# Five changes of order and one of engine in a decoder layer on eight cores of Trainium2

## The chip, the cores and the metric

The kernel runs on the 8 NeuronCores of one Trainium2 chip. Each core computes 128 of the 1024 rows of the output by itself; no core waits for another. The metric is the device time of the slowest core, in microseconds (us). A core has the matrix engine (TensorE; PE in the profile, and PEld for its weight loads), VectorE (DVE), ScalarE (ACT), GpSimd (POOL) and SyncE (SP), which here issues the loads. Each takes its instructions in order; they meet through semaphores only.

## The reference

A hybrid decoder layer in float32, on x of 1024 x 1024 (cut to what matters here):

```
h = rms_norm(x, g1);  proj = h @ w_in
r_q, r_k, r_v, r_g, n_q, kc, vc, ks, vs, kw, vw, n_g, m_g = split(proj)
ret = silu(r_g) * group_norm(retention(r_q, r_k, r_v))     # 8 heads, 64 wide keys
nsa = nsa_attention(n_q, kc, vc, ks, vs, kw, vw, n_g)      # 16 heads: compressed,
                                                           # selected, window branch
mix = (sigmoid(m_a) * ret + sigmoid(m_b) * nsa) @ w_out
x = x + rms_norm(mix, g2)
u, v = split(rms_norm(x, g3) @ w_ffn_in)
x = x + rms_norm((silu(u) * v) @ w_ffn_out, g4)
x = x + sigmoid(rms(x) @ w_ple_gate) * (p @ w_ple)
```

The compressed branch passes its keys and values through a small MLP with a GELU; each branch of the attention has a softmax with an exponential.

## The kernel before, in words

**Products.** Every large product is made with three matmuls (`mm3`, L315 to L317): each operand is split in a high part (ScalarE rounds it into the matmul type) and a low part (the rest, by a subtraction on VectorE), and high x high, high x low and low x high are added in PSUM. So each operand passes through ScalarE and then VectorE before PE may use it.

**The weight stream.** All weights are cut in 147 units of up to 128 x 1024 (two contraction tiles of 512 columns). `WeightStream.load` issues a unit's load on SyncE when the unit that had its slot has been split; `split_high` (L296) and `split_low` (L304) make the two parts into four pairs of buffers, so the high part of unit u waits until unit u - 4 has been used. Every engine's program calls them by hand between its other work: `split_high(act, u + PAIRS)` means "up to this unit", and the place of the call is the place in that engine's queue. Slots grow from 5 to some 20 as memory comes free.

**Stages.** `NormAndKeySums` makes the rows' rstd, the retention keys of seven past tiles (`kz`, weighted with the decay, two buffers in turn; `kz_hi`, `kz_lo`) and their sums with x. VectorE makes `kz` of tile t from PSUM (L538), ScalarE `kz_hi` (L481), and VectorE `kz_lo` (L517, in `key_low`) behind the next tile's `kz`. x tiles are split as well (`x_split`, two buffers); the first two are ready early, the third stands behind the keys on both engines. `OwnRetention` projects the core's own rows (`rv0`, `rv1`, `rq`, `nq0`, `nq1`, `nq2`, four units each); after `nq0`, ScalarE copies the turned keys and queries out of PSUM (L671, `kq_out`) and VectorE spreads the queries (L700); the scores (L759) come behind `nq1`. `KeysAndValues` projects values and keys; in its last part ScalarE runs two GELUs, splits the window keys (L937), loads the exponential's table by a dummy exponential (L939), and splits compressed keys (L942), queries (L947) and select keys (L948). `Attention` runs eight pairs of heads in an order written out by hand (`PE_ROUND` and others). `Tail` has the output projection, a norm (`N1`), the FFN, a norm (`N2`) and the gate.

**The two norms** (class `Norm`). ScalarE squares y in two halves, GpSimd makes rstd, VectorE multiplies (`product`) and adds to x in parts (`add`, L1556), PE turns each part (`turn`, L1575), ScalarE and VectorE split it (`t_hi`; `make_low`, L1567 for N1, L1564 for N2), and the following product (`u0` after N1, `pg0` after N2) needs only the parts that its unit reads. N1 has parts of 1, 1, 2 and 4 tiles, all turned ahead of the first product; N2 has 2, 2 and 4, and the last is turned behind the third tile's product. `square_x` squares the new x for the next rstd. Eight matmuls that nothing reads (L1803) stand ahead of N1.

## Time and profile before

| | |
|---|---|
| median of 3 runs | 505.61 us (504.97 to 506.7) |
| the profiled execution | 505.12 us |
| its span on the slowest core (5) | 503.3 us |
| spans of the cores | 499.8 to 503.3 us |
| PE, DVE, ACT, POOL busy on core 5 | 486.2 (97%), 355.7 (71%), 315.5 (63%), 52.1 (10%) us |

The profile is of one execution. The span runs from the first to the last instruction of a core; the execution's time has about 1.8 us more around it. A core's granted clock is 1.0 at TensorE's full speed (2.4 GHz) and 0.5 at the lower level (1.2 GHz). Where a row says `[0.83 <-DVE w_lo L304]`, the engine was idle for 0.83 us before it and the named instruction ended the wait; "issue" means that the profile shows no releaser.

### The profile page before, as it was taken

How to read it: one execution, taken by the hardware profiler on the slowest of the kernel's cores; microseconds unless marked ns; L12 is line 12 of the kernel's file. 1: busy time of each engine (PE TensorE's matmuls, PEld its weight loads, DVE VectorE, ACT ScalarE, POOL GpSimd, SP SyncE). 2: the span in 40 equal slices, each digit the busy share in tenths (PEclk: the TensorE clock that was granted, in tenths of full speed). 3: DMA queues.
4: the chain of work that ended last, by engine and by line, in shares of the span. 5: the costliest groups of instructions: out<-in, count | busy, mean ns of one | idle time of the engine just before them, and what ended most of it. 6: DMA issues, size and time to landing. Idle time of an engine off the chain costs nothing.

```text
span 503.3 us, 7077 instructions; the slowest of 8 cores (499.8 to 503.3 us)
## 1 busy us (share of the span) xinstructions
PE 486.2 (97%) x2592; PEld 412.4 (82%) x2592; DVE 355.7 (71%) x529; ACT 315.5 (63%) x490; POOL 52.1 (10%) x70
## 2 busy tenths in 40 slices
PE   8999999999899999999899999999998999999996
PEld 7888788898699888998688888888876878888865
DVE  2813843357853654233799999999989889999986
ACT  4762652346734400124898898878877788787865
POOL 0003000300021000000621511411101000000010
PEclk9999999999999999999999999999998999999999
DMA  6996000597992511021523433936319999999961
GB/s 196 338 333 185 3 0 1 157 265 209 283 266 95 158 42 43 1 72 42 174 86 117 128 125 116 302 138 210 125 61 284 346 346 320 335 332 346 314 241 43
DMA packets 27811, 90.35 MB, mean 179 GB/s; under 512 B 3872, under 2 KB 4512, under 8 KB 27680
## 3 DMA queue, kind: packets, MB, share of 16 engines
q1 hardware_dynamic: 27632, 89.88, 56.2%
q8 instruction: 21, 0.34, 0.3%
q14 instruction: 14, 0.11, 0.1%
q10 hardware_dynamic: 144, 0.00, 0.0%
HBM read 89.35 MB, written 0.52 MB: 179 GB/s over the span
## 4 chain that ended last, share of the span: by engine, by line
PE 75%; DVE 13%; ACT 7%; issue 4%; POOL 0%; DVEq 0%; ACTq 0%; POOLq 0%
PE ps L315 21%; PE ps L316 21%; PE ps L317 21%; DVE w_lo L304 4%; PE ps L1420 3%; ACT w_hi L296 2%; DVE probs_t_lo L1355 2%; DVE probs L1342 2%; PE ps L1432 2%; PE ps L1433 2%; PE ps L1084 1%; PE ps L557 1%; DVE probs L1350 1%; ACT probs_t_hi L1302 1%; DVE kz L538 1%
## 5 line engine op out<-in xcount | busy, mean ns | idle before, releaser
L304 DVE TENSOR_TENSOR w_lo<-stage,w_hi 128x1024 fp32r<-128x1024 f32 (+2 forms) x147 | 176.8, 1229 | 28.9 <-ACT w_hi L296 26.3
L296 ACT ACTIVATE w_hi<-stage 128x1024 fp32r<-128x1024 f32 (+2 forms) x147 | 149.9, 1039 | 70.8 <-PE ps L317 57.4
L315 PE MATMUL ps<-w_hi,h_hi 128*128 128x512 f32 (+2 forms) x152 | 55.8, 367 | 1.7 <-DVE w_lo L304 1.7
L316 PE MATMUL ps<-w_lo,h_hi 128*128 128x512 f32 (+2 forms) x152 | 55.2, 363 | 0.0
L317 PE MATMUL ps<-w_hi,h_lo 128*128 128x512 f32 (+2 forms) x152 | 55.1, 362 | 0.0
L315 PE MATMUL ps<-w_hi,own_t_hi 128*128 128x512 f32 (+1 forms) x128 | 49.7, 388 | 2.4 <-DVE own_t_lo L1564 1.3
L316 PE MATMUL ps<-w_lo,own_t_hi 128*128 128x512 f32 (+1 forms) x128 | 48.9, 382 | 0.0
L317 PE MATMUL ps<-w_hi,own_t_lo 128*128 128x512 f32 (+1 forms) x128 | 48.8, 381 | 0.0
L1302 ACT ACTIVATE probs_t_hi<-ps 128x512 fp32r<-128x512 f32 x56 | 32.5, 594 | 14.7 <-PE ps L1433 10.0
L1355 DVE TENSOR_TENSOR probs_t_lo<-ps,probs_t_hi 128x512 fp32r<-128x512 f32 x56 | 37.1, 684 | 1.5 <-ACT probs_t_hi L1302 1.3
L315 PE MATMUL ps<-h_hi,w_hi 128*128 128x512 f32 (+2 forms) x104 | 37.6, 362 | 0.0
L1290 ACT ACTIVATE probs<-probs,least 128x640 f32<-128x640 f32 (+2 forms) x48 | 36.8, 770 | 1.3 <-DVE least L1342 1.3
L316 PE MATMUL ps<-h_lo,w_hi 128*128 128x512 f32 (+2 forms) x104 | 37.5, 360 | 0.0
L317 PE MATMUL ps<-h_hi,w_lo 128*128 128x512 f32 (+2 forms) x104 | 37.5, 360 | 0.0
L1420 PE MATMUL ps<-ident,probs 128*128 128x128 f32 x224 | 32.6, 273 | 2.6 <-DVE probs_t_lo L1355 2.4
L315 PEld LDWEIGHTS ps<-w_hi,h_hi 128*128 128x128 f32 x152 | 28.6, 188 | 6.2 <-DVE w_lo L304 2.6
L317 PEld LDWEIGHTS ps<-w_hi,h_lo 128*128 128x128 f32 x152 | 28.6, 188 | 4.4
L315 PEld LDWEIGHTS ps<-w_hi,own_t_hi 128*128 128x128 f32 x128 | 24.5, 191 | 9.1 <-issue 2.2
L316 PEld LDWEIGHTS ps<-w_lo,h_hi 128*128 128x128 f32 x152 | 28.7, 188 | 3.6
L1420 PEld LDWEIGHTS ps<-ident,probs 128*128 128x128 f32 x224 | 25.6, 140 | 5.9 <-issue 3.2
L512 DVE TENSOR_TENSOR x_split_lo<-x_rows,x_split_hi 128x512 fp32r<-128x512 f32 x14 | 9.6, 691 | 27.4 <-ACT x_split_hi L458 27.4
L317 PEld LDWEIGHTS ps<-w_hi,own_t_lo 128*128 128x128 f32 x128 | 24.5, 191 | 4.6
(231 smaller groups left out, 996.7 us busy)
## 6 DMA issues: line engine op xcount, KB each, us to landing
stage<-in_weights SPq DMA_DIRECT2D x139, 512.0 KB, 14.3
x_rows<-in_x SPq DMA_DIRECT2D x8, 512.0 KB, 14.0
x_turned<-in_x_t SPq DMA_DIRECT2D x7, 512.0 KB, 11.7
stage<-in_weights SPq DMA_DIRECT2D x4, 304.0 KB, 4.1
w1k<-in_w_k SPq DMA_DIRECT2D x1, 1152.0 KB, 9.8
stage<-in_weights SPq DMA_DIRECT2D x2, 384.0 KB, 7.7
x_turned<-in_x_t SPq DMA_DIRECT2D x2, 256.0 KB, 4.3
stage<-in_weights SPq DMA_DIRECT2D x2, 256.0 KB, 6.0
```

Source lines behind the costliest of these rows:

```text
L296: self.nc.scalar.activation(self.hi[u % self.PAIRS][:, 0:self.U.width(u)], self.stage(u), ACT.Copy)\
L304: self.nc.vector.tensor_tensor(self.lo[u % self.PAIRS][:, 0:w], self.stage(u), self.hi[u % self.PAIRS][:, 0:w].bitcast(F32), ALU.subtract)\
L315: nc.tensor.matmul(out, a[0], b[0], start=start, stop=False)
L316: nc.tensor.matmul(out, a[0], b[1], start=False, stop=False)
L317: return nc.tensor.matmul(out, a[1], b[0], start=False, stop=stop)
L1290: m = nc.scalar.activation(e[:, hh, a:a + size], e[:, hh, a:a + size], ACT.Exp, bias=self.least[:, slot, b, hh:hh + 1], scale=-1.0, accum_ ...
L1302: nc.scalar.activation(self.t_hi[:, i % 2, :], K.ps[:, 4 + i % 2, :], ACT.Copy).then_inc(self.high, 1)
L1342: m = nc.vector.tensor_tensor_reduce(e[:, hh, a:a + size], src, d[:], SLOPE[2 * pair + hh], 3e38, ALU.add, ALU.min, self.least[:, slot, b, ...
L1355: nc.vector.tensor_tensor(self.t_lo[:, i % 2, :], K.ps[:, 4 + i % 2, :], self.t_hi[:, i % 2, :].bitcast(F32), ALU.subtract)\
L1420: m = nc.tensor.transpose(K.ps[:, 4 + i % 2, col:col + P], self.E[pair % 2][:, hh, a:a + P], K.ident[:])
L1432: nc.tensor.matmul(self.O, v, self.t_hi[:, i % 2, cols], start=(n == 0 and c == 0), stop=False)
L1433: m = nc.tensor.matmul(self.O, v, self.t_lo[:, i % 2, cols], start=False, stop=(n == NBATCH - 1 and c == 1))
```

## The change

Six edits:

1. `kz_lo` of past tiles 1, 3 and 5 is made by GpSimd, behind its other work of this stage, with a semaphore of its own; VectorE makes those of 0, 2, 4 and 6. Who reads `kz` or `kz_lo` waits for the right one of the two.
2. The copies of the turned keys and queries (ScalarE) and the spread (VectorE) move from behind `nq0` to behind the first weight split of `nq1`.
3. The dummy exponential moves from behind the window key splits to behind the second GELU.
4. N1's last part of four tiles becomes two parts of two. Three parts are turned ahead of `u0`; the last two are turned behind the products of tile 1. VectorE adds both ahead of the third low part.
5. N2's three parts are all turned ahead of `pg0`, and VectorE adds all three ahead of the first low part. The low part of the third weight unit of `pg0` stands behind the last low part of x.
6. ScalarE makes the high part of `pg0`'s fourth weight unit ahead of N2's `square_x` instead of behind it.

```diff
--- before.py
+++ after.py
@@ -348,8 +348,9 @@
         pe.wait_ge(S.low_made, u + 1)
         for i, k in enumerate(tiles):
             m = mm3(K.nc, out, (x_hi(k), x_lo(k)), S.pair(u, slice(i * n, (i + 1) * n)), k == 0, k == last)
-            if norm is not None and norm.nth and k == norm.parts[0].stop:
-                norm.turn(pe, 2)
+            if norm is not None and k == 1:
+                for n in range(3, len(norm.parts)):
+                    norm.turn(pe, n)
         m.then_inc(S.used, 1)
         if u - units_of(S, name)[0] in after:
             after[u - units_of(S, name)[0]]()
@@ -396,6 +397,7 @@
         self.weighted, self.hi_out, self.lo_out = sem("decay_weighted"), sem("hi_out"), sem("lo_out")
         self.row_turned, K.row_out = sem("row_turned"), sem("row_out")
         self.keyed, self.decayed, self.kz_high, self.kz_low = sem("rk_keyed"), sem("rk_decayed"), sem("rk_high"), sem("rk_low")
+        self.kz_low_odd = sem("rk_low_by_gpsimd")
         self.own_out, self.x_high, self.x_low = sem("rk_own_out"), sem("x_high"), sem("x_low")
         K.x_used, K.s_high, K.s_low = sem("x_used"), sem("sum_high"), sem("sum_low")
         self.u0, self.u1 = units_of(K.S, "rk")
@@ -436,6 +438,10 @@
         nc.gpsimd.tensor_tensor(zeta, zeta, self.square_inv[:, 0:PAST].unsqueeze(2).to_broadcast([P, PAST, RH]), ALU.mult)\
             .then_inc(self.weighted, 1)
         nc.gpsimd.tensor_scalar(K.half_rstd[:], K.rstd[:, PAST:NT], 0.5, None, ALU.mult).then_inc(self.weighted, 1)
+        for t in range(1, PAST, 2):
+            pool.wait_ge(self.kz_high, t + 1)
+            nc.gpsimd.tensor_tensor(self.kz_lo[:, t, :], self.kz[:, t % 2, :], self.kz_hi[:, t, :].bitcast(F32), ALU.subtract)\
+                .then_inc(self.kz_low_odd, 1)
 
     def scalar(self, act):
         nc, K, S = self.nc, self.K, self.K.S
@@ -517,6 +523,9 @@
             nc.vector.tensor_tensor(self.kz_lo[:, t, :], self.kz[:, t % 2, :], self.kz_hi[:, t, :].bitcast(F32), ALU.subtract)\
                 .then_inc(self.kz_low, 1)
 
+        def key_free(t):
+            above_zero(dve, self.kz_low_odd if t % 2 else self.kz_low, t // 2)
+
         def sum_low(half):
             for j in range(HB):
                 k = HB * half + j
@@ -534,10 +543,10 @@
         dve.wait_ge(self.weighted, 2)
         for t in range(PAST):
             dve.wait_ge(self.keyed, t + 1)
-            above_zero(dve, self.kz_low, t - 1)
+            key_free(t)
             nc.vector.tensor_tensor(by_head(self.kz[:, t % 2, :]), by_head(K.ps[:, t, :]),
                                     zeta[:, t, :].unsqueeze(2).to_broadcast([P, RH, RDK]), ALU.mult).then_inc(self.decayed, 1)
-            if t:
+            if t % 2:
                 key_low(t - 1)
         key_low(PAST - 1)
         for n in range(self.SLOTS, PAST + self.SLOTS):
@@ -577,7 +586,9 @@
             for t in range(PAST):
                 n = PAST * half + t
                 pe.wait_ge(self.x_low, n + 1)
-                pe.wait_ge(self.kz_low, t + 1)
+                pe.wait_ge(self.kz_low, t // 2 + 1)
+                if t:
+                    pe.wait_ge(self.kz_low_odd, (t + 1) // 2)
                 for j in range(HB):
                     cols = slice(j * P, (j + 1) * P)
                     m = mm3(nc, K.ps[:, HB * half + j, :], (self.x_hi[:, n % self.SLOTS, cols], self.x_lo[:, n % self.SLOTS, cols]),
@@ -655,6 +666,10 @@
             a, b = units_of(S, name)
             for u in range(a, b):
                 S.split_high(act, u + S.PAIRS)
+                if name == "nq1" and u == a:
+                    act.wait_ge(self.turned, 2)
+                    for dst, bank in ((self.k_t, self.KT_BANK), (self.q_t, self.QT_BANK)):
+                        nc.scalar.activation(flat(dst[:]), K.ps[:, bank, :], ACT.Copy).then_inc(self.kq_out, 1)
             act.wait_ge(S.used, b)
             if name in ("rv0", "rv1"):
                 ch = int(name[-1])
@@ -665,10 +680,6 @@
                 c = QUERIES.index(name)
                 nc.scalar.activation(K.nq[:, c * HALF:(c + 1) * HALF], K.ps[:, self.NQ_BANK[c], :], ACT.Copy, scale=own)\
                     .then_inc(K.nq_out, 1)
-            if name == "nq0":
-                act.wait_ge(self.turned, 2)
-                for dst, bank in ((self.k_t, self.KT_BANK), (self.q_t, self.QT_BANK)):
-                    nc.scalar.activation(flat(dst[:]), K.ps[:, bank, :], ACT.Copy).then_inc(self.kq_out, 1)
 
     def scalar_late(self, act):
         nc, K = self.nc, self.K
@@ -683,6 +694,12 @@
             a, b = units_of(S, name)
             for u in range(a, b):
                 S.split_low(dve, u + S.PAIRS)
+                if name == "nq1" and u == a:
+                    dve.wait_ge(self.kq_out, 2)
+                    q_turned = K.ps[:, self.QT_BANK, :].rearrange("p (a n) -> p a n", a=RP)
+                    for e in range(2):
+                        rows = slice(e * RDK, (e + 1) * RDK)
+                        nc.vector.tensor_copy(self.q_spread[rows, :, e, :], q_turned[rows]).then_inc(self.spread, 1)
             if name in ("rv0", "rv1"):
                 ch = int(name[-1])
                 dve.wait_ge(self.zeroed, 2)
@@ -692,12 +709,6 @@
                         rows, cols = slice(e * RDK, (e + 1) * RDK), slice(e * RDV, (e + 1) * RDV)
                         nc.vector.tensor_copy(self.state[rows, 2 * ch + pp, cols], K.ps[rows, self.STATE_BANK[ch][pp], cols])\
                             .then_inc(self.state_out, 1)
-            if name == "nq0":
-                dve.wait_ge(self.kq_out, 2)
-                q_turned = K.ps[:, self.QT_BANK, :].rearrange("p (a n) -> p a n", a=RP)
-                for e in range(2):
-                    rows = slice(e * RDK, (e + 1) * RDK)
-                    nc.vector.tensor_copy(self.q_spread[rows, :, e, :], q_turned[rows]).then_inc(self.spread, 1)
             if name == "nq1":
                 dve.wait_ge(self.landed, AFTER_X + 16)
                 for half in range(2):
@@ -932,11 +943,12 @@
             hidden, active, rows = ((self.hid_k, self.gk, DK), (self.hid_v, self.gv, DV))[g]
             nc.scalar.activation(active[:], hidden[:, :, 0:NCMP], ACT.Gelu_apprx_tanh, bias=self.bias[0:rows, g:g + 1])\
                 .then_inc(self.active, 1)
+            if g == NG - 1:
+                nc.scalar.activation(K.one_exp[:], K.gain_pre[:, 0:1], ACT.Exp, scale=0.0)
             for h in range(2):
                 act.wait_ge(self.kw_out, 2 * g + h + 1)
                 nc.scalar.activation(K.kw_hi[:, g, self.KW_COLS[h]], self.kw[:, g, self.KW_COLS[h]], ACT.Copy).then_inc(self.kw_high, 1)
 
-        nc.scalar.activation(K.one_exp[:], K.gain_pre[:, 0:1], ACT.Exp, scale=0.0)
         act.wait_ge(self.zeroed, 3)
         act.wait_ge(self.mapped, 1)
         nc.scalar.activation(K.kw_hi[:, :, self.cmp_cols], self.out_k.rearrange("p (g n) -> p g n", g=NG), ACT.Copy).then_inc(self.high, 1)
@@ -1578,14 +1590,14 @@
     def tensor(self, pe, tiles):
 
         if tiles[0] == 0:
-            for n in range(len(self.parts) - self.nth):
+            for n in range(3):
                 self.turn(pe, n)
         pe.wait_ge(self.low, self.done + 1 + sum(tiles[-1] >= part.stop for part in self.parts))
 
 
 class Tail:
-    H_BANK = (6, 5, 3, 7)
-    MIX_TURNED, FFN_TURNED = [slice(0, 1), slice(1, 2), slice(2, 4), slice(4, 8)], [slice(0, 2), slice(2, 4), slice(4, 8)]
+    H_BANK = (6, 5, 3, 7, 4)
+    MIX_TURNED, FFN_TURNED = [slice(0, 1), slice(1, 2), slice(2, 4), slice(4, 6), slice(6, 8)], [slice(0, 2), slice(2, 4), slice(4, 8)]
     U_BANK, V_BANK, A_BANK, F_BANK = (0, 1), (2, 3), (4, 5), (6, 7)
     LAST = [slice(0, HALF), slice(HALF, HALF + HALF // 2), slice(HALF + HALF // 2, DM)]
     X_BANK, G_BANK, E_BANK = (0, 3, 1), (2, 3, 6), (4, 5)
@@ -1712,6 +1724,7 @@
         self.N2.square_y(act, 1)
         high(act, self.end("ple1") + S.PAIRS - 1)
         self.N2.scalar(act)
+        high(act, self.end("ple1") + S.PAIRS)
         self.N2.square_x(act)
         for name in ("ple0", "ple1", "pg0", "pg1", "pg2"):
             self.split(high, act, name)
@@ -1736,9 +1749,11 @@
         self.N1.make_low(dve, 0)
         self.N1.make_low(dve, 1)
         self.N1.add(dve, 3)
+        self.N1.add(dve, 4)
         self.N1.make_low(dve, 2)
         low(dve, out_end - 1 + S.PAIRS)
         self.N1.make_low(dve, 3)
+        self.N1.make_low(dve, 4)
         rstd = self.N1.rstd[:, 1:2]
 
         def hidden(i):
@@ -1775,11 +1790,10 @@
         self.N2.product(dve, 1)
         self.N2.add(dve, 0)
         self.N2.add(dve, 1)
+        self.N2.add(dve, 2)
         self.N2.make_low(dve, 0)
         self.N2.make_low(dve, 1)
         low(dve, self.end("ple0") - 1 + S.PAIRS)
-        self.N2.add(dve, 2)
-        low(dve, self.end("ple0") + S.PAIRS)
         self.N2.make_low(dve, 2)
         for name in ("ple0", "ple1", "pg0", "pg1", "pg2"):
             self.split(low, dve, name)
```

## Rows read from the trace of the kernel before

**Rows 1.** Cores: span and mean granted clock of PE

```profile
core 2: 501.7 us, clock 0.999
...
core 5: 503.3 us, clock 0.996
```

**Rows 2.** Waits of PE on core 5: total, times, longest

```profile
PE ps L315 <- DVE w_lo L304: 2.7, 3, 1.3
...
PE ps L1575 <- DVE x_own L1556: 1.5, 2, 1.0
```

**Rows 3.** Timeline of the key tiles: start, duration, what, [idle before <-releaser]

```profile
49.38 0.69 DVE L538 TENSOR_TENSOR kz<-ps,consts 128x512 f32<-128x512 f32 x1
...
50.10 0.63 ACT L481 ACTIVATE kz_hi<-kz 128x512 fp32r<-128x512 f32 x1 [0.94 <-DVE kz L538]
...
57.44 0.69 DVE L512 TENSOR_TENSOR x_split_lo<-x_rows,x_split_hi 128x512 fp32r<-128x512 f32 x1 [0.40 <-ACT x_split_hi L458]
...
58.19 0.50 PE L315 MATMUL ps<-kz_hi,x_split_hi 128*128 128x512 f32 x1 [0.89 <-DVE x_split_lo L512]
```

**Rows 4.** GpSimd by form (mean ns after the comma), then timeline 277 to 285

```profile
L888 POOL TENSOR_TENSOR ks_split_lo<-ks,ks_split_hi 96x1024 fp32r<-96x1024 f32 x2 | 4.8, 2394 | 84.5 <-ACT ks_split_hi L948 84.5
...
278.39 2.41 POOL L1255 TENSOR_TENSOR gn_row<-gn_row,rg_raw 128x1024 f32<-128x1024 f32 x1
...
279.87 2.01 DVE L304 TENSOR_TENSOR w_lo<-stage,w_hi 128x1024 fp32r<-128x1024 f32 x1
```

**Rows 5.** Timeline at the turned queries: ScalarE, VectorE, PE

```profile
129.68 2.02 ACT L296 ACTIVATE w_hi<-stage 128x1024 fp32r<-128x1024 f32 x2
...
134.31 1.06 ACT L296 ACTIVATE w_hi<-stage 128x1024 fp32r<-128x1024 f32 x1 [0.84 <-DMA stage<-in_weights]
...
129.84 1.41 DVE L700 COPY rq_spread<-ps 64x512 f32<-64x512 f32 x2 [0.32 <-ACT rq_t L671]
...
137.86 2.62 DVE L304 TENSOR_TENSOR w_lo<-stage,w_hi 128x1024 fp32r<-128x1024 f32 x3
...
132.56 0.50 PE L315 MATMUL ps<-w_hi,h_hi 128*128 128x512 f32 x1 [1.33 <-DVE w_lo L304]
```

**Rows 6.** Timeline at the exponential table

```profile
233.46 0.87 ACT L937 ACTIVATE kw_hi<-kw 96x320 fp32r<-96x320 f32 x2 [7.14 <-DVE kw L996]
...
234.34 1.28 ACT L939 ACT_TABLE_LOAD   x1
...
236.42 0.47 PE L315 MATMUL ps<-w_hi,own_hi 128*128 128x512 f32 x1 [0.83 <-issue]
...
240.90 0.47 PE L315 MATMUL ps<-kw_hi,nq_split_hi 96*128 96x512 f32 x1 [0.31 <-DVE least L1342]
```

**Rows 7.** Timeline at the first norm; then busy us by engine, PEclk, DMA, GB/s

```profile
384.42 0.62 DVE L1567 SCALAR_TENSOR_TENSOR own_t_lo<-ps,gain_ffn,own_t_hi 128x128 fp32r<-128x128 f32 x2 [0.16 <-ACT own_t_hi L1524]
...
385.75 0.66 PE L1575 MATMUL ps<-ident,x_own 128*128 128x128 f32 x4 [1.00 <-DVE x_own L1556]
...
388.66 1.22 DVE L304 TENSOR_TENSOR w_lo<-stage,w_hi 128x1024 fp32r<-128x1024 f32 x1
...
387.00:388.00 1.00, 1.00 (x4) 0.79 (x3) 0.72 (x3) 0.59 (x3) 0.00 (x0) 0.50 0.87 328
```

**Rows 8.** Timeline at the second norm

```profile
485.38 0.50 PE L315 MATMUL ps<-w_hi,own_t_hi 128*128 128x512 f32 x1 [0.54 <-DVE own_t_lo L1564]
...
485.63 1.22 DVE L304 TENSOR_TENSOR w_lo<-stage,w_hi 128x1024 fp32r<-128x1024 f32 x1
...
489.77 0.50 PE L315 MATMUL ps<-w_hi,own_t_hi 128*128 128x512 f32 x1 [0.72 <-DVE own_t_lo L1564]
...
489.93 3.89 ACT L296 ACTIVATE w_hi<-stage 128x1024 fp32r<-128x1024 f32 x4
...
492.38 0.47 PE L315 MATMUL ps<-w_hi,own_t_hi 128*128 128x512 f32 x1 [0.95 <-DVE w_lo L304]
```

**Rows 9.** Waits on core 1 between 470 and 480 us

```profile
ACT w_hi L296 <- DMA stage<-in_weights: 0.7, 1, 0.7
```

## The prediction

> **What bounds the kernel now.** I read the spans of the cores first, then the waits of the matrix engine (PE), then the timeline around each wait that the change touches. PE is busy for 97% of the span, so the time is PE's work plus its few gaps, and an edit pays only what it takes out of a gap. Core 5 ends last, and its mean clock of 0.996 is below core 2's 0.999 [rows 1]: the reader is to see that some of the 1.6 us between the two is clock, not waiting. PE's waits are short and few, and the two longest lines, 2.7 us for weight low parts and 1.5 us for the norm's sum `x_own`, lie at places that the change touches [rows 2]. The timelines show five places. Elsewhere PE runs on without a wait, so time won early should reach the end, provided that the weights in HBM follow.
>
> **Part 1, the routing key tiles (near 50 us).** Per tile, VectorE makes `kz` (0.69 us), ScalarE its high part (0.63), VectorE its low part; seven tiles follow each other at 1.39 us, VectorE's two operations. PE is behind this, busy, until it needs the third x tile, whose split stands at the end of both queues: it waits 0.89 us, to 58.19 [rows 3]. The change gives the low parts of tiles 1, 3 and 5 to GpSimd; `kz` 3 and 5 must then wait for GpSimd, since there are two `kz` slots. No row shows this GpSimd operation. The nearest is the same subtraction on 96x1024, 2.394 us [rows 4]; half the elements give 1.20, I take 1.25. The new cycle from `kz` 3 to `kz` 5 is 0.69 + 0.63 + 1.25 + about 0.2 of handovers = 2.77 us, against 2 x 1.39 = 2.78: nothing is won there. Only the start is better: `kz` 3 needs no low part of tile 2 ahead of it and comes at 50.6, where 49.38 + 1.39 = 50.77 stood; `kz` 6 comes about 0.2 earlier. Behind it stand high part 6, the own keys' copy and the x split, then PE: 0.2 gained. Bounds: if GpSimd takes 1.10, it wins 0.4; if it takes as long as on twice the elements (2.41 [rows 4]), two of them are on the path, 2 x 1.16 lost.
>
> The rows also show the two engines shutting each other out: a weight low part from 279.87 took 2.01 us, where 1.22 is usual [rows 8]; it began while GpSimd multiplied `gn_row`, which ended at 280.80, and 280.80 + 1.1 is about its end [rows 4]. In my schedule the GpSimd operations (49.2 to 50.5, 52.0 to 53.3, 54.8 to 56.0) fall between VectorE's low parts, which are over at 49.3 and 51.9 and start again at 53.9 and 56.1, so this costs nothing. A collision would cost one low part (0.69) each on the path, at most 1.4 for two.
> The Trainium skill, "SBUF — State Buffer", section "SBUF: two separate sides", has the rule: a VectorE operation with two SBUF inputs and a GpSimd operation exclude each other for a whole instruction. It speaks against moving such work to GpSimd, and the trace agrees; by the rule's worst case this part would be a loss of 1.2 instead of a gain of 0.2.
>
> **Part 2, the turned queries (near 130 us).** After `nq0`, ScalarE copies the turned keys and queries, and VectorE spreads the queries (129.84 to 131.25), ahead of the next unit's low part; PE waits for that 1.33 us, to 132.56 [rows 5]. The change lets one more unit through first. The high part of that unit started at 129.68 directly behind the two copies, with no wait for a load [rows 5], so its weights were in by then. The two copies, some 0.5 us each (0.63 for an operation of that width [rows 3], overlapped), put its earliest start at 128.7; I take the middle, 129.1: high part to 130.2, low part to 131.4, PE at 131.45, 1.1 us early. The copies end at 131.2 and the spread, in the queue behind the low part, runs 131.45 to 132.86; the score products wait for it until 132.9, some 0.05 us, and the unit behind it has its low part at 134.1, before PE asks. So 1.1 is won here. Part of it is late next: the high part at 134.31 waited for its load [rows 5], whose issue no edit makes earlier, and after it VectorE has the decay products and then the low part that starts at 137.86 and ends at 139.1. PE reached that unit only after 6 products, the eight score products (about 1.5) and 18 products more, 0.23 apart: 132.56 + 1.5 + 1.5 + 4.3 = 139.9. It can come at most 0.75 earlier. I take 0.75; bounds 0.3 and 1.1.
>
> **Part 3, the exponential table (near 235 us).** The table load, 1.28 us, stands between the last window key high part and the compressed keys' high part, and PE waits 0.83 to 236.42 and, behind the query splits and the first bias, again to 240.90 [rows 6]. The change puts it behind the second GELU, where ScalarE idles for 7.14 us waiting for the window keys [rows 6]: cover enough for 1.28, and without it the load would only move back to where it was. Everything that ScalarE does next comes 1.4 earlier (load and the small activation). PE gains 0.83 at the first place (236.42 - 0.83 = 235.59 is where its turns end), and by the second, which hangs on ScalarE and VectorE, 1.3 in all: the rest of 1.4 is PE's own work between the two. GpSimd's subtraction of the select keys moves with them. I take 1.3; bounds 0.8 and 1.4. No load is issued at a new time by this.
>
> **Part 4, the first norm (near 385 us).** The last part's sum and its four turns stood before the first product: PE waited 1.00 us to 385.75, and the four turns put the first product at 386.16. The change starts them when two low parts are there, 384.42 + 0.62 [rows 7], so at 385.1, and turns the rest behind two tiles. The same eight low operations and eight turns remain, and one more start of a sum costs VectorE about 0.1, for which it has the 0.28 us that it used to wait for ScalarE behind. But VectorE's low part of the fourth unit ends at 389.9 either way (388.66 + 1.22 [rows 7]). PE would be there at 389.75 (385.1, four turns of 0.13 and 18 products at 0.23); now, at full clock, it would come at 386.16 + 4.2 = 390.4. So on such a core only 0.5 is won.
> Core 5 is not at full clock: it shows 0.50 at 387 [rows 7], and four products in that microsecond. Before it, PE had waited 1.5 us in two pieces around eight short turns [rows 2]. This is what core 5's 0.996 is, and the 1.6 us to core 2 [rows 1]. With the change the first wait, 0.5, stays, and of the second, which began at 384.75, 0.35 is left before products come. Core 2 kept its clock through the longer waits. I expect no fall on any core. For the slowest core the part is then 1.6 + 0.5 = 2.1; if the clock falls all the same, PE is the later again and 1.06 is won.
>
> **Part 5, the second norm (near 489 us).** PE waited 0.72 us for the last part's low half at 489.77 and 0.95 for a weight low part at 492.38, as its high part (489.93) was queued behind the squares of x [rows 8]. Now: the last sum ahead of the low parts (0.7 for its width, as [rows 3] have it; it ends at 485.0, and the first low part, which had to wait for ScalarE anyway, is 0.15 later), all turns first, PE's first product at 485.55 instead of 485.38. The second unit at 486.95, when its low part (485.63 + 1.22 [rows 8]) is there. Then x low part to 487.5 and the third unit's low part to 488.6: PE at 488.67, 1.1 early. The fourth unit's high part now runs at 486.4, its low part 488.55 to 489.8: PE goes on at 490.05 and reaches the next units at 491.4 instead of 493.85. VectorE's further low parts, 1.22 each, end at 491.0, 492.2, 493.4, 494.6, always ahead of PE. Won: 2.4; the squares of x move by 1.1 and are wanted only by the last sigmoids. Bounds 1.7 and 2.5.
>
> **The weights.** On core 1 ScalarE already waits 0.7 us for a load between 470 and 480 [rows 9], so the loads of these cores' last units are hardly ahead of PE. The stream is started by events in front of the first norm and so moves with parts 1 to 3, but not with part 4. I take 0.2 off for that, bounds 0 and 1.5.
>
> **Sum.** 0.2 + 0.75 + 1.3 + 2.1 + 2.4 - 0.2 = 6.55 us. The profiled execution took 505.12 (span 503.3 and 1.8 around it), which gives 498.6; it lies 0.49 under the median of 505.61, so 499.1 for the median. I say 499.0. The sum of the upper bounds (0.4, 1.1, 1.4, 2.1, 2.5) is 7.5, or 498.1, and the medians themselves move by some 0.8.
>
> **Rivals.**
> The clock still falls in the first norm: part 4 gives 1.06, 500.1. For it: core 5 fell, and the change leaves part of the wait. Against: the idleness is more than halved. Chance 0.12.
> The weight stream holds PE: part 4 and up to 1 us more are given back, 500.9. For it: the wait on core 1. Against: core 5, the slowest, shows none. Chance 0.15.
> GpSimd is the slower: part 1 costs 1.2 to 2.3, 500.4 to 501.5. For it: the lockout and a cycle that is even only by my 1.25. Chance 0.13.
> Slower than before: `kz` 3 and 5 each wait for GpSimd, with VectorE's queue behind them; every microsecond more in each GpSimd operation costs two. It takes 1.25 + 3.3 = 4.5 us each to eat the other 6.5; at 5.5 us the time would be 507.5. Against: on twice the elements it took 2.4 us. Chance 0.03.
> The parts do not add up, as PE finds another late operand behind each: about 504.8. Chance 0.04.
> The forecast has 0.53.
>
> **How the numbers follow.** The range from 497.6 to 502.3 reaches over the first three rivals and, downwards, over the upper bounds; 0.1 is left above it and 0.05 below. A measurement of this kernel can tell about 0.3%, 1.5 us, from no change: faster means under 504.1. Only the last two rivals are not: faster 0.93, same 0.04, slower 0.03.
>
> **What would show it.** PE's wait for `x_split_lo` near 58 us down to about 0.65, GpSimd operations of 1.2 to 1.3 us; the wait near 132 down to about 0.2 and a new one of 0.3 near 139; the table load in ScalarE's idle time near 227 and no PE gap at 236; the granted clock 1.00 on all cores through the first norm; PE through the second norm with a wait of 0.2 to 0.4 in place of 0.72 and 0.95. The prediction is wrong if GpSimd operations last over 1.6 us, if a core shows 0.50 after the first norm, or if ScalarE waits for loads in several places between 440 and 485 us.

## The result, and the profile after

The changed kernel took 499.79 us (median of 8 runs, the lowest 499.14) against 505.56 us for the kernel before (8 runs); the ratio is 0.9886, with a 95% interval of 0.9873 to 0.990. The forecast was 499.0 us, with a range of 497.6 to 502.3. The profiled execution took 499.35 us, 1.75 more than its longest span. Two of those eight of the changed kernel (518.41 and 557.91 us), in which a die ran at a lower clock for a long stretch, are in the median but not in the ratio, and such executions are left out of all times below, which leaves two of some kernels and none of `undo_norm1`, whose cores 4 and 5 are left out of the table as well.

The cores of the changed kernel: span and mean granted clock.

```profile
core 0: 497.3 us, clock 0.998
core 1: 497.6 us, clock 0.999
...
core 5: 496.8 us, clock 0.998
core 6: 495.0 us, clock 1.000
```

Core 5, the slowest before [rows 1], has lost 6.5 us, and the sum of the forecast for it was 6.55. But core 1 is now the last; it lost 3.5 us, from 501.1. The 0.8 us between the two are the whole miss, and the question of this study. Nor is it always core 1: in the six other executions that are used, cores 0, 1, 3, 4 and 6 came last, and core 5 in none (495.1 to 496.8 us).

PE's waits on core 5, to be held against [rows 2], where `w_lo` had 2.7 us in 3 and `x_own` 1.5 us in 2:

```profile
PE ps L315 <- DVE x_split_lo L518: 0.8, 1, 0.8
PE ps L315 <- DVE w_lo L304: 0.8, 1, 0.8
...
PE ps L1587 <- DVE x_own L1568: 0.7, 2, 0.5
PE ps L315 <- DVE own_t_lo L1579: 0.3, 1, 0.3
```

The key tiles on core 5, which answer to [rows 3] and [rows 4]. This core came to them 0.14 us earlier (47.05 against 47.19).

```profile
49.10 1.29 POOL L443 TENSOR_TENSOR kz_lo<-kz,kz_hi 128x512 fp32r<-128x512 f32 x1 [4.70 <-ACT kz_hi L487]
...
50.50 0.69 DVE L547 TENSOR_TENSOR kz<-ps,consts 128x512 f32<-128x512 f32 x1 [0.57 <-POOL kz_lo L443]
...
53.34 0.69 DVE L547 TENSOR_TENSOR kz<-ps,consts 128x512 f32<-128x512 f32 x1 [0.75 <-POOL kz_lo L443]
...
57.22 0.69 DVE L518 TENSOR_TENSOR x_split_lo<-x_rows,x_split_hi 128x512 fp32r<-128x512 f32 x1 [0.40 <-ACT x_split_hi L464]
57.96 0.50 PE L315 MATMUL ps<-kz_hi,x_split_hi 128*128 128x512 f32 x1 [0.82 <-DVE x_split_lo L518]
```

GpSimd takes 1.29 us, the cycle from `kz` 3 to `kz` 5 is 2.84, and PE's wait goes from 0.89 to 0.82.

The turned queries on core 5 [rows 5], and then on core 1:

```profile
128.80 1.06 ACT L296 ACTIVATE w_hi<-stage 128x1024 fp32r<-128x1024 f32 x1 [0.86 <-DMA stage<-in_weights]
...
131.15 1.41 DVE L702 COPY rq_spread<-ps 64x512 f32<-64x512 f32 x2
131.17 0.50 PE L315 MATMUL ps<-w_hi,h_hi 128*128 128x512 f32 x1 [0.75 <-DVE w_lo L304]
```

```profile
129.10 1.06 ACT L296 ACTIVATE w_hi<-stage 128x1024 fp32r<-128x1024 f32 x1 [1.01 <-DMA stage<-in_weights]
...
131.47 0.50 PE L315 MATMUL ps<-w_hi,h_hi 128*128 128x512 f32 x1 [1.00 <-DVE w_lo L304]
```

PE goes on with the unit ahead of the spread, but that unit's high part now waits for its load on both cores. One more line of the kernel before is needed to judge core 5: in that execution PE had waited once already, behind a late load, for the unit ahead.

```profile
129.57 0.50 PE L315 MATMUL ps<-w_hi,h_hi 128*128 128x512 f32 x1 [0.42 <-DVE w_lo L304]
```

The exponential table on core 5 [rows 6]: the load stands in ScalarE's idle time, PE's gap at 236 is gone, and VectorE shows a pause that was not there before.

```profile
225.20 1.28 ACT L947 ACT_TABLE_LOAD   x1
...
237.39 0.82 DVE L1354 CUSTOM_DVE_ANT_0 probs<-ps,d_win 128x640 f32<-128x640 f32 x1 [0.18 <-issue]
...
238.52 0.48 PE L315 MATMUL ps<-kw_hi,nq_split_hi 96*128 96x512 f32 x1 [0.27 <-DVE least L1354]
```

The first norm on core 5 [rows 7], then two microseconds of it by engine with the granted clock (the third column from the end):

```profile
382.51 0.87 DVE L1568 SCALAR_TENSOR_TENSOR x_own<-y,n_mix_rstd,x_own 128x256 f32<-128x256 f32 x2
382.65 0.50 PE L315 MATMUL ps<-w_hi,own_t_hi 128*128 128x512 f32 x1 [0.34 <-DVE own_t_lo L1579]
...
384.15 0.60 PE L1587 MATMUL ps<-ident,x_own 128*128 128x128 f32 x4
```

```profile
384.00:385.00 1.00, 1.00 (x8) 0.86 (x7) 1.00 (x1) 0.43 (x2) 0.00 (x0) 1.00 0.98 365
385.00:386.00 1.00, 1.00 (x6) 0.68 (x6) 0.81 (x4) 1.00 (x4) 0.00 (x0) 1.00 1.03 352
```

The wait of 1.00 is now 0.34, and the clock stays at 1.00 with six products in a microsecond, where [rows 7] had 0.50 and four.

The second norm on core 5 [rows 8]. From PE's first product to the first narrow one it took 8.47 us before (485.38 to 493.85), and 6.07 now:

```profile
480.84 0.66 PE L1587 MATMUL ps<-ident,x_own 128*128 128x128 f32 x4 [0.22 <-DVE x_own L1568]
481.25 0.48 PE L315 MATMUL ps<-w_hi,own_t_hi 128*128 128x512 f32 x1
...
487.32 0.28 PE L315 MATMUL ps<-w_hi,own_t_hi 128*128 128x256 f32 x1
```

Core 0 had nothing in its place of [rows 9] and now waits for weights at 470 to 480 us, and through them PE for the sum behind:

```profile
ACT w_hi L296 <- DMA stage<-in_weights: 1.6, 2, 1.3
...
PE ps L1587 <- DVE x_own L1568: 1.0, 1, 1.0
```

**A table by stages.** Eight cores do the same work without waiting for one another, so a stage's length (from the start of one named PE instruction to that of the next, read from the traces) tells an edit from a disturbance: an edit shows on all eight cores, a late load on some. In stage E there is one more thing that differs by core: the last store of the output lands 1.7 us after its issue on some cores and 2.0 to 2.1 on others (in the changed kernel on cores 0 to 3), so 25.7 in place of 25.4 is no late load. A is from the first turn of the own queries to the first retention output (part 2), B from the first product of the compressed values to the first turned probabilities (part 3), C from N1's first turn to the first turn of the FFN (part 4), D from there to the last FFN turn, E from there to the end (part 5). Where one number stands it holds on all cores within 0.1 us.

```
kernel              A, cores 0 to 7                             B     C                       D          E, cores 0 to 7
before              14.8 14.9 14.4 14.3 14.1 15.4 14.9 14.7     14.0  21.8 x3, 23.4 x5        68.5       27.8 28.0 27.7 27.9 27.7 27.7 27.7 27.7
after               13.7 15.0 13.8 13.6 14.0 14.6 13.4 14.9     12.7  21.6                    68.5       26.8 25.9 25.7 25.8 25.5 25.4 25.5 25.6
undo_turned         14.3 14.9 15.1 15.1 15.7 14.5 15.1 18.1     12.7  21.6                    68.5       25.5 25.5 25.8 25.7 25.5 25.4 25.4 25.5
undo_table          14.1 13.3 13.5 14.1 13.8 13.1 13.6 13.8     14.0  21.6                    68.5       25.5 25.4 25.7 25.7 25.4 25.4 25.4 25.5
undo_norm1          14.2 13.6 13.5 13.1  -    -   14.4 14.0     12.7  21.8 x4, 23.4, 23.5     68.5       25.5 25.4 25.5 25.4  -    -   25.5 25.5
norm1_again         14.8 14.4 14.8 13.5 14.5 13.6 15.5 14.2     12.7  21.8 x6, 23.4 x2        68.5       26.8 25.8 25.5 25.4 26.6 25.5 28.4 25.4
undo_norm2          14.3 13.8 14.3 14.9 13.9 13.3 14.7 14.8     12.7  21.6                    68.5       27.8 27.7 27.7 27.8 27.8 27.7 27.8 27.8
undo_gpsimd         14.3 14.5 14.9 15.1 13.2 14.1 13.9 15.0     12.4  21.6                    68.5       26.0 26.1 26.2 26.0 27.3 26.0 25.4 26.3
gpsimd_twice        14.7 13.7 13.8 14.8 14.3 16.3 14.5 14.5     12.7  21.6                    68.5       26.8 25.4 25.6 26.6 25.7 26.1 26.6 25.8
after_again         14.3 13.8 15.3 14.8 14.2 13.8 14.1 14.5     12.7  21.6                    68.5       26.1 25.5 26.6 25.6 27.0 25.6 25.9 25.8
three_nops          13.8 15.0 13.5 14.5 15.1 14.6 14.2 14.7     12.7  21.6                    to 69.7    25.5 28.1 25.4 27.1 27.2 28.0 26.4 26.5
x_early             13.1 14.3 14.8 14.9 14.1 14.4 14.4 14.8     12.7  21.6                    to 71.4    25.4 26.3 25.6 27.5 25.7 28.0 25.4 27.4
x_early_no_gpsimd   13.5 14.3 14.5 14.9 14.6 15.5 13.9 14.2     12.4  21.6                    to 68.8    25.4 26.4 27.5 25.4 25.5 26.5 27.4 28.6
x_early_half_loads  14.2 15.2 15.1 13.8 14.7 14.6 14.5 14.2     12.8  21.6                    68.5       25.5 25.5 25.5 25.4 25.8 25.8 25.4 25.5
```

### The profile page after: what moved, and what is told of

Read it like the earlier page. It is cut to its first block, busy times and chain, and to the rows that moved or that the text cites. A ratio compares the mean times of both kernels' runs of the same rounds, so it can differ in the third digit from the quotient of the medians.

```text
span 497.6 us, 7079 instructions; the slowest of 8 cores (495.0 to 497.6 us)
## 1 busy us (share of the span) xinstructions
PE 483.6 (97%) x2592; PEld 410.1 (82%) x2592; DVE 353.5 (71%) x527; ACT 316.0 (64%) x490; POOL 56.8 (11%) x73
## 4 chain that ended last, share of the span: by engine, by line
PE 71%; DVE 12%; ACT 7%; issue 4%; DMA 3%; POOL 1%; SPq 0%; DVEq 0%; ACTq 0%; POOLq 0%
PE ps L315 21%; PE ps L316 20%; PE ps L317 20%; DVE w_lo L304 4%; PE ps L1432 3%; ACT w_hi L296 3%; DVE probs_t_lo L1367 2%; DVE probs L1354 2%; DMA x_turned<-in_x_t 2%; DMA stage<-in_weights 2%; PE ps L1445 2%; PE ps L1444 2%; PE ps L1096 1%; DVE probs L1362 1%; ACT probs_t_hi L1314 1%
## 5 line engine op out<-in xcount | busy, mean ns | idle before, releaser
L1314 ACT ACTIVATE probs_t_hi<-ps 128x512 fp32r<-128x512 f32 x56 | 32.5, 595 | 14.6 <-PE ps L1445 9.9
L315 PEld LDWEIGHTS ps<-w_hi,h_hi 128*128 128x128 f32 x152 | 28.6, 188 | 7.0 <-DVE w_lo L304 2.3
L317 PEld LDWEIGHTS ps<-w_hi,h_lo 128*128 128x128 f32 x152 | 28.6, 188 | 4.5
```

The source lines that it names most:

```text
L315: nc.tensor.matmul(out, a[0], b[0], start=start, stop=False)
L317: return nc.tensor.matmul(out, a[1], b[0], start=False, stop=stop)
L1314: nc.scalar.activation(self.t_hi[:, i % 2, :], K.ps[:, 4 + i % 2, :], ACT.Copy).then_inc(self.high, 1)
```

## The experiments

The first five each undo one part of the change and leave the other four; the diffs are against the changed kernel and cut to the core.

**undo_turned** (part 2):

```diff
-                if name == "nq1" and u == a:
-                    act.wait_ge(self.turned, 2)
...
+            if name == "nq0":
+                act.wait_ge(self.turned, 2)
```

> The changed kernel with the copies and the spread of the turned queries back behind nq0. Theory A (each part has its own worth, and they add up): PE reaches the first scores and the first products behind nq2 some 0.8 us later than in the changed kernel on cores whose weight loads near 129 us were in time (core 5), and at the same time on a core that waits for the load there (core 1); 500.2 us where the changed kernel has 499.8. Theory B (a later wait absorbs it): no later start at the value projections on any core, 499.8.

Measured: 500.47 and 501.96 us. Stage A, by its median core, is 15.1 us against 13.7 to 14.3 in the three other kernels of the same chip that keep part 2: 0.8 to 1.4 us. The stage spreads too much to hold that figure for exact: over all twelve kernels with the part the median core takes 13.7 to 14.6 us, and in the kernel before 14.7. What the part does show clearly is where PE waits: over 0.7 us at this unit on 14 of the 16 cores without the part, on 10 of 96 with it. Theory A missed on the core that it named: core 5 took 14.5 us here and 14.6 in the changed kernel.

Core 7 took 3.2 us more for this stage than in the changed kernel, and most of that is not the edit. The load of one unit came late by itself, PE waited 3.05 us, and then the clock was low:

```profile
129.39 1.06 ACT L296 ACTIVATE w_hi<-stage 128x1024 fp32r<-128x1024 f32 x1 [4.58 <-DMA stage<-in_weights]
...
131.76 0.80 PE L315 MATMUL ps<-w_hi,h_hi 128*128 128x512 f32 x1 [3.05 <-DVE w_lo L304]
```

```profile
130.00:131.00 1.00, 0.00 (x0) 0.00 (x0) 0.53 (x1) 1.00 (x3) 0.00 (x0) 1.00 0.84 299
...
132.00:133.00 1.00, 1.00 (x3) 0.81 (x4) 0.94 (x2) 1.00 (x2) 0.00 (x0) 0.50 0.62 115
```

**undo_table** (part 3):

```diff
-            if g == NG - 1:
-                nc.scalar.activation(K.one_exp[:], K.gain_pre[:, 0:1], ACT.Exp, scale=0.0)
...
+        nc.scalar.activation(K.one_exp[:], K.gain_pre[:, 0:1], ACT.Exp, scale=0.0)
         act.wait_ge(self.zeroed, 3)
```

> The changed kernel with the table load back behind the window key splits. Theory A: the first softmax turn comes 1.3 us later on every core, and so does the end: 501.1. Theory B (the rounds of the attention take it up by their own waits): 1.3 at the first turn, under 0.5 at the last product of the attention: 500.2.

Measured: 500.98 us (4 runs). Stage B is back at 13.97 us on all cores, from 12.74, so the part is worth 1.2 us, and PE's gap is back:

```profile
231.07 1.28 ACT L950 ACT_TABLE_LOAD   x1
233.15 0.47 PE L315 MATMUL ps<-w_hi,own_hi 128*128 128x512 f32 x1 [0.84 <-issue]
```

**undo_norm1** (part 4), and the same kernel once more as **norm1_again**, beside the changed kernel itself as **after_again**:

```diff
-[slice(0, 1), slice(1, 2), slice(2, 4), slice(4, 6), slice(6, 8)]
+[slice(0, 1), slice(1, 2), slice(2, 4), slice(4, 8)]
-            for n in range(3):
+            for n in range(len(self.parts)):
```

> The changed kernel with the first norm as before (parts of 1, 1, 2 and 4, all turned ahead). Theory A (the wait of PE is what lets the clock fall): some of the eight cores show a granted clock of 0.50 for about 3.4 us behind the first norm, as five did in the kernel before, and these lose 1.9 us; a core at full clock loses 0.25; time 501.5 us (slowest core). Theory B (the clock stayed up in the changed kernel by where the cores happened to stand): no core falls, 500.1 us.

> Part 4 undone once more. Theory (PE's longer wait in the first norm lets the granted clock fall on some cores): from the first norm turn to the first hidden turn, a core takes 21.8 us where its clock stays, and 23.2 to 23.5 us where it shows 0.5 after the wait, and which cores these are differs from run to run; with part 4 none of 80 core traces shows it. Time 500.7 to 501.5 us, by whether the slowest core is among them. Rival (part 4 is only an order that saves 0.15 us): 499.8 to 500.1 us.

> The changed kernel unchanged, on the chip of the three runs beside it. Theory (the last stage is held up by the weight stream on some cores): its stages of fixed work repeat to 0.1 us on every core (keys to attention 12.7 us, first norm 21.6 us, FFN 68.5 us), while the stretch of the turned queries and the one from the last hidden turn to the end spread over the cores by 1 us and more, the latter from 25.4 us upwards, and not on the same cores as before. Rival (each core has a fixed delay of its own): cores 0 and 1 are again the slowest, with 26.8 and 25.9 us at the end. Time 499.8, 499.2 to 500.4 us.

Measured: `undo_norm1` gave no time that can be compared. `norm1_again` took 502.10 and 503.21 us; `after_again` 501.28 (median of 5 runs, 500.81 to 502.99). Both lie above what was expected; the kernel before took 505.81 and 510.07 on this chip, so it may be a slower one. With two runs in such a spread the times decide nothing. The traces do. Stage C is 21.8 us where the clock stays and 23.4 where it falls, which it did on three cores of the one and two of the other, never the same set. Core 3 of `norm1_again`, first PE's wait and then the clock:

```profile
382.83 0.66 PE L1584 MATMUL ps<-ident,x_own 128*128 128x128 f32 x4 [1.00 <-DVE x_own L1565]
```

```profile
382.00:383.00 1.00, 0.17 (x1) 0.17 (x2) 1.00 (x4) 0.50 (x2) 0.00 (x0) 1.00 1.14 315
...
384.00:385.00 1.00, 1.00 (x4) 0.71 (x3) 0.72 (x3) 0.67 (x3) 0.00 (x0) 0.50 0.84 283
```

With the old norm the clock fell on 10 of 24 cores (before, `undo_norm1`, `norm1_again`), with the new one on none of 88 (eleven kernels). `after_again` has the latest end on cores 4 (27.0 us) and 2 (26.6), with 26.1 on core 0 and 25.5 on core 1, and core 0 has 25.4 or 25.5 in seven other kernels of the table: no core has a delay of its own, and the rival of that expectation falls.

**undo_norm2** (part 5, which is edits 5 and 6):

```diff
-        self.N2.add(dve, 2)
...
+        self.N2.add(dve, 2)
+        low(dve, self.end("ple0") + S.PAIRS)
         self.N2.make_low(dve, 2)
```

> The changed kernel with the second norm as before (third part turned behind the third tile, the fourth weight unit's high part behind the squares). Theory A: 2.1 to 2.4 us later on every core behind the last hidden turn, 502.1 us. Theory B (the weight loads set the end there): under 1 us on most cores, 500.7 us.

Measured: 501.50 and 501.65 us. Stage E is 27.7 or 27.8 us on all cores. The changed kernel's best cores have 25.4, so the part is worth 2.3 us where weights are in time. Its two edits (5 and 6) were not undone one by one.

**undo_gpsimd** (part 1), and its opposite, **gpsimd_twice**, in which GpSimd makes each of its three low parts twice:

```diff
+            pool.wait_ge(self.kz_low_odd, t)
+            nc.gpsimd.tensor_tensor(self.kz_lo[:, t, :], self.kz[:, t % 2, :], self.kz_hi[:, t, :].bitcast(F32), ALU.subtract)\
+                .then_inc(self.kz_low_odd, 1)
```

> The changed kernel with all seven key low parts on VectorE again. Theory A (the cycle is even, the start is 0.2 to 0.3 better): PE waits 0.9 us for the third x split, against 0.8, 0.1 to 0.3 us later on every core; the time can't be told from the changed kernel's (499.8 to 500.1). Theory B (GpSimd is the slower and costs): the wait is below 0.6 us, time 499.5 or less.

> The changed kernel with each of GpSimd's three low parts made twice, one after the other, so each takes 1.3 + 0.1 us more. Theory A (a cycle of kz, high part and GpSimd's low part, with two turns on the path): PE's wait for the third x split grows by twice that, from 0.8 to 3.5 us, and the time to 502.5. Theory B (GpSimd's part is hidden behind PE, and the x split alone sets the wait): 0.8 us as before, 499.8.

Measured: `undo_gpsimd` 500.97 us (3 runs; ratio to before 0.9901, 0.9865 to 0.9938), `gpsimd_twice` 506.15 (9 runs; ratio 1.0002, 0.9985 to 1.0019). Undoing the part costs 0.09 us at the key tiles (from the first `kz` to PE's third x tile 11.00 us against 10.91, on all cores) and gives 0.3 us in stage B, 12.4 against 12.7. VectorE's pause ahead of the first bias operation, 0.18 us of these 0.3, is not there:

```profile
237.47 0.81 DVE L1348 CUSTOM_DVE_ANT_0 probs<-ps,d_win 128x640 f32<-128x640 f32 x1
```

`gpsimd_twice` took 3.7 us more than the 502.5 that I had expected. That was counted from 499.8; `undo_gpsimd`, on the same chip, took 500.97, so some 1.2 of the 3.7 us are not the edit's. Core 5:

```profile
52.15 0.69 DVE L550 TENSOR_TENSOR kz<-ps,consts 128x512 f32<-128x512 f32 x1 [1.94 <-POOL kz_lo L446]
...
52.89 0.50 PE L315 MATMUL ps<-kz_hi,x_split_hi 128*128 128x512 f32 x1 [0.91 <-DVE kz L550]
...
56.34 0.69 DVE L550 TENSOR_TENSOR kz<-ps,consts 128x512 f32<-128x512 f32 x1 [2.11 <-POOL kz_lo L446]
...
59.12 0.69 DVE L526 TENSOR_TENSOR kz_lo<-kz,kz_hi 128x512 fp32r<-128x512 f32 x1 [0.69 <-ACT kz_hi L490]
59.14 1.81 POOL L446 TENSOR_TENSOR kz_lo<-kz,kz_hi 128x512 fp32r<-128x512 f32 x1
...
60.22 1.28 DVE L521 TENSOR_TENSOR x_split_lo<-x_rows,x_split_hi 128x512 fp32r<-128x512 f32 x1 [0.40 <-ACT x_split_hi L467]
61.55 0.80 PE L315 MATMUL ps<-kz_hi,x_split_hi 128*128 128x512 f32 x1 [2.92 <-DVE x_split_lo L521]
```

```profile
61.00:62.00 1.00, 0.45 (x1) 0.45 (x2) 1.00 (x2) 1.00 (x3) 0.00 (x0) 0.69 0.00 0
62.00:63.00 1.00, 1.00 (x4) 0.72 (x4) 1.00 (x2) 0.60 (x1) 0.00 (x0) 0.50 0.00 0
```

`kz` 3 comes 1.37 us later and `kz` 5 another 1.37, as the forecast's rival put it ("every microsecond more in each GpSimd operation costs two"): 2.7 us. The last GpSimd operation then meets VectorE: it starts 0.02 us behind a low part of VectorE's and takes 1.81 us, and `x_split_lo`, which starts before it ends, takes 1.28 where 0.69 is usual, 0.6 more. PE pays most of these 3.3 us in two waits, 0.91 and 2.92 in place of 0.82. The second is followed by a granted clock of 0.50 on seven of eight cores, which puts them 1.6 us behind core 1 by the end of the key stage. In the whole, core 1, whose clock stayed, ends 2.5 us later than in the changed kernel, the other cores 5.8 to 7.9.
The Trainium skill, "SBUF — State Buffer", section "SBUF: two separate sides", has the rule of this meeting, that two such operations shut each other out for a whole instruction. The rows agree: the overlaps are 0.67 and 0.73 us, and the operations that started second are 0.52 and 0.59 longer.

**three_nops** asks what the pause hangs on:

```diff
+        for _ in range(3):
+            nc.vector.nop(nofuse=True)
         dve.wait_ge(self.g_landed, 16)
```

> The changed kernel with three empty instructions put at the head of VectorE's program for the keys, where it waits for a load anyway, so that VectorE's stream is as long as without part 1. Theory (part 1 costs 0.3 us at 236 us because every later VectorE instruction stands three places earlier in its stream, and the pause of 0.17 us before the first bias operation hangs on that place): the pause is gone, and the stretch from the compressed values to the first probabilities takes 12.4 us in place of 12.7 on all cores. Rival (it hangs on something else in part 1, such as the waits on the new semaphore): pause and 12.7 us stay. The time itself moves by 0.3 us at most: 499.5 against 499.8 us.

Measured: 501.96 us (4 runs), pause and 12.7 us on all cores as in the changed kernel. My theory falls; that the pause comes with part 1 is shown (it is in none of the kernels without it), its cause stays open. The end of the kernel was late on six cores here, without an edit near it.

**x_early** puts the split of the third x tile ahead of the last key tile's high and low part, which takes away PE's wait at 58 us; **x_early_no_gpsimd** does so without part 1; **x_early_half_loads** does so with half the bytes in the last loads, which leaves half of those weights out and makes the output wrong.

```diff
         for t in range(PAST):
+            if t == PAST - 1:
+                x_split(self.SLOTS)
             act.wait_ge(self.decayed, t + 1)
...
+        x_split(self.SLOTS)
         key_low(PAST - 1)
```

```diff
+            w = self.U.width(u) // (2 if u >= self.U.at["f30"] else 1)
+            sp.dma_start(self.stage(u)[:, 0:w], self.dram[u][:, 0:w]).then_inc(self.landed[self.slot[u]], 16)
```

> The changed kernel, and the third x tile's split ahead of the last key tile's high and low parts on ScalarE and VectorE. Theory A (PE waits there for the place of the split in two queues alone): the wait of 0.8 us near 57 us goes, nothing comes in its place, 499.0 us. Theory B (the last key tile's low part is late next): a new wait of 0.3 us or more within the next 12 us, 499.5.

> The same with all key low parts on VectorE. Theory A: without the wait for the x split, GpSimd's part is worth nothing: PE has no wait over 0.3 us near 57 us, the same time as x_early, 499.0. Theory B: GpSimd's part is what makes room, and a wait of 0.3 us or more shows here: 499.3.

> The kernel with the third x split early, and in addition each weight unit from the fourth chunk of the second FFN product on loads only the first half of its columns (the other half of the buffer keeps what an earlier unit left there, so these products use wrong weights); all instructions on the engines are the same. Theory (the weight stream, which is at its full rate from 380 us on, holds up the end of the kernel on some cores): ScalarE has no wait for a load after 440 us, every core takes 68.5 us for the FFN turns and 25.4 us from the last of them to the end, where cores 3, 5 and 7 had 27.5, 28.0 and 27.4, and the time falls to 498.0 to 498.8 us. Rival (the end is late for another reason, such as the order on VectorE or the clock): these cores keep 27 us and more, and the time stays near 501 us.

Measured: `x_early` 501.2 us (4 runs, 499.28 to 503.34), `x_early_no_gpsimd` 501.37 (3 runs), `x_early_half_loads` 498.84 (4 runs, 498.54 to 498.90). The wait of 0.8 us is gone on all cores and the key stage is about 1.1 us shorter, the same with GpSimd and without; yet the kernel is no faster than `undo_gpsimd` beside it on the chip (500.97), and its times spread over 4 us. The mean core did keep most of the gain: its span over the executions is 496.6 us in both kernels, against 497.3 in `undo_gpsimd`. It is the slowest core that does not: in stages D and E cores 3, 5 and 7 take 2.1 to 4.8 us more than the best. Core 7 of `x_early`, waits from 440 us on, and the share of the DMA engines (the last but one column) at 430:

```profile
ACT w_hi L296 <- DMA stage<-in_weights: 11.4, 22, 1.9
```

```profile
430.00:440.00 10.00, 10.00 (x45) 8.28 (x45) 8.94 (x8) 8.38 (x9) 0.00 (x0) 1.00 1.00 336
```

With half the bytes no core waits for a load there, stage E is 25.4 to 25.8 us everywhere (the 0.3 us are the last store's), and four runs agree within 0.4 us; `after_again`, on the same chip, took 501.28; of the 2.4 us between the two up to 1.1 is the early split, which it lacks. So the end of the kernel hangs on the weight stream on whichever cores it comes late. That the time won at 58 us is what makes the stream late is not shown: core 0 of `x_early` came to the first norm earliest of the eight (377.9 us) and has no late load, and `three_nops`, which won nothing there, ends late on six cores. `x_early` and `x_early_no_gpsimd` were tried as versions that might beat both kernels, and neither does.

## Why the prediction was right, and where it missed

- **Part 1** (forecast 0.2, sum row for row): GpSimd's 1.29 us in place of 1.25 and a cycle of 2.84 in place of 2.77 left 0.09, and PE's wait at 0.82 where about 0.65 was foreseen. Behind it stand the 0.3 us of stage B that come with this part, so as a whole it costs about 0.2. The price of a slower GpSimd, two microseconds for one, was right in kind and short in size, as neither the meeting with VectorE nor the clock's fall behind a wait of 2.9 us was in it.
- **Part 2** (0.75): the number fits on core 5, in part by luck. PE goes on at 131.17, 1.1 us earlier once the 0.3 us that the core was ahead is taken off, and 0.9 us are left at the retention outputs. But the wait itself went from 1.33 only to 0.75, where 0.2 was foreseen; another 0.42 us is the earlier wait at 129.57, a late load of that execution, which did not come again. The reason given, that the unit's weights were in by then, did not hold: its high part waited 0.86 us for them. The new wait of 0.3 near 139 did not come either. On core 1 the high part waited until 129.10, PE's wait went from 1.33 to 1.00, and stage A took 15.0 us, 14.9 before: nothing was won. That is the largest part of core 1's miss. Over the cores stage A spreads by 1.0 us or more in every kernel, before too.
- **Part 3** (1.3): 1.2 us on every core, kept through the 135.7 us of attention. What comes with part 1 took 0.3 of a gain that would have been 1.5, above the forecast's bound of 1.4.
- **Part 4** (2.1 on core 5): right in mechanism. Core 5's stage C went from 23.4 to 21.6, 1.8 us, of which the clock's 1.6 came as put. On a core at full clock the term was 0.5 and measured 0.2. The fourth unit's low part, on which PE then stands, ended where it was foreseen (6.27 us behind the norm's first turn), but PE started 0.14 behind it, and the next tiles took another 0.1 longer than in the kernel before.
- **Part 5** (2.4): 2.1 to 2.3 on cores 3 to 6. On core 0 it was 0.9, as the load at 475 us was late and PE waited 0.95 us for `x_own`, and as its last store landed 0.3 later.
- **The weights** (0.2 off, bounds 0 and 1.5) is the step that was mis-sized, and with it the choice of core. The sum was made on core 5 alone, which had been last because of its clock. Once that is mended the cores stand close together, and the last one is one to which memory came late, at whatever place: 0.95 us at 475 us on core 0; on core 1 a load near 129 us and 0.3 us of the last store, with no late load at the end; in `after_again` 1.6 us at the end of core 4. `x_early_half_loads` puts the price on the end: 25.4 to 25.8 us where others reach 28.6.
- **The sum**: 6.55 forecast and 6.5 measured on core 5 agree in part by luck. Parts 1, 3, 4 and 5 together gave 0.6 us less than put there. This core lost nothing to weights at its end (0.2), it started 0.1 to 0.2 us earlier, and part 2, with the old late load in it, gave 0.1 more.

The rival of the weight stream, with its 0.15, named the place (the stretch of core 1's wait, between 470 and 480 us) but on core 0, and not the rule, that a maximum over eight cores pays for each one's late load. Its time, 500.9, is part 4 alone given back; with the "up to 1 us more" that it names it reaches 501.9. The other four did not come: GpSimd took 1.29 us, the clock stayed, the parts add up stage by stage. One of the signs of being wrong did show in small: core 0's ScalarE waited twice for loads between 470 and 480 us.

## What to carry to other kernels

Where several cores do the same work by themselves, sum the edits for each core that is within reach of the slowest, and read each stage on all of them: here what stayed within 0.1 us was the program, and what spread was loads, the last store and the clock. A wait of PE costs its length and, on some cores, a further 1.6 us at half the clock behind it, so the longest waits, and waits around a few short matmuls, can be worth more than their row says. Before a wait in front of a saturated stream is removed, look at the DMA share behind it: from 380 us on it is 1.0 here, and of 1.1 us won at 58 us the mean core kept 0.7 and the slowest nothing.

## What the runs showed of the hardware that was not expected

- The granted clock goes to 0.50 for three to four microseconds not only in the first norm: also behind a wait of 2.92 us at 61 us (seven of eight cores), one of 3.05 us at 131 us (one core), one of 2.22 us at 16 us (core 2 of `norm1_again`), and waits of 1.34 and 0.23 us around four turns at 481 us (one core of `x_early_no_gpsimd`). But waits of 2.18 and 0.23 us at the same place (core 6 of `norm1_again`) left it at 1.00, and so did the 1.3 us of part 2's unit on every core that had them. The same waits of 0.46 and 1.00 us around eight turns let it fall on 10 cores and not on 14.
- VectorE shows a pause of 0.17 to 0.21 us ahead of its first bias operation at 237 us on every core of every kernel with GpSimd's key parts whose bias is not held up by the table load, 180 us after those parts are done. Three empty instructions do not move it.
- With all weights in time, the executions of `x_early_half_loads` agree within 0.4 us; with full loads those of `after_again`, on the same chip, spread over 2.2 us, and those of `x_early` over 4.
